# A hybrid decoder layer on eight cores: the samples' state scan reordered, and the first phase joined to the mixer

## What was changed

Seven things change. (1) In the scan the state products of sequence b are issued first, into banks 0 to 3. (2) The state is cast to bfloat16 by GpSimd and turned in bfloat16, in two banks. (3) The product of the carried state with C is made per sequence with 4 columns, copied out by ScalarE, and all of it is turned back after the loop; the mask of C goes. (4) Rows of the state are 1 KB in the load and the store, and VectorE combines 256 columns at a time. (5) The gating after the loop goes to GpSimd, and the scaling is in halves. (6) Five loads of the second FFN's weights move from sequences 1 to 9 to sequences 11 to 15. (7) The barrier "endA" goes; the mixer's first loads and constants are issued while the first FFN ends, and the last two transposed row tiles have buffers of their own.

```diff
             def to_rows(b):
-                Sb = Q["S0"][b % 3]
-                pe.wait_ge(*S0d[b % 3].at(b))
-                for hq in range(4):
-                    p = hbank(("stt", b, hq), ACTd)
-                    for hi in range(4):
-                        ins = pe.transpose(p[:, hi * 128:(hi + 1) * 128], Sb[:, 4 * hq + hi, :], ID[:, :])
-                    ins.then_inc(*PEd.up(("sttp", b, hq)))
+                pe.wait_ge(*PLd.at("sbf", b))
+                for half in range(2):
+                    bank(4 + half, (ACTd, ("stt", b, half)))
+                    for ci in range(8):
+                        hc = 8 * half + ci
+                        ins = pe.transpose(BANKB[4 + half][:, ci * 128:(ci + 1) * 128], Q["SBF"][b % 2][:, hc * 128:(hc + 1) * 128], IDB[:, :])
+                    ins.then_inc(*PEd.up(("sttp", b, half)))
...
+            def carried_y(b):
+                p = hbank(("yot", b), ACTd)
+                pe.wait_ge(*ACTd.at("stt", b, 1))
+                for hc in range(16):
+                    ins = pe.matmul(p[:, hc * 4:(hc + 1) * 4], Q["STT"][b % 2][:, hc * 128:(hc + 1) * 128],
+                                    CTs[:, hc // 2, :].rearrange("p (t b) -> p t b", b=nq)[:, :, b], start=True, stop=True)
+                ins.then_inc(*PEd.up(("yo", b)))
...
             for b in range(nq):
-                if b + 1 < nq:
-                    to_rows(b + 1)
+                new_state(b)
                 if b % 2 == 0:
                     within(b // 2)
                 else:
                     within_y(b // 2)
                 for n, what, q in carried(b):
                     turn_out(n, what, q)
-                new_state(b)
-            pe.wait_ge(*DVEd.at("syn"))
+                carried_y(b)
+                if b + 1 < nq:
+                    to_rows(b + 1)
+            pe.wait_ge(*ACTd.at("yot", nq - 1))
+            for q in range(4):
+                p = bank(q, (DVEd, ("st1", 2 * q + 1)))
+                for hi in range(4):
+                    ins = pe.transpose(p[0:P, hi * 128:(hi + 1) * 128], Q["YOT"][:, 4 * q + hi, :], ID[:, :])
+                ins.then_inc(*PEd.up(("yor", q)))
...
# VectorE, the combine
-                for hc in range(16):
-                    if hc % 4 == 0:
-                        v.wait_ge(*PEd.at("stp", b, hc // 4))
+                for g in range(8):
+                    if g % 2 == 0:
+                        v.wait_ge(*PEd.at("stp", b, g // 2))
...
# GpSimd
+        for b in range(16):
+            g.wait_ge(*S0d[b % 3].at(b))
+            if b >= 2:
+                g.wait_ge(*PEd.at("sttp", b - 2, 1))
+            g.tensor_copy(Q["SBF"][b % 2], Q["S0"][b % 3].rearrange("p a b -> p (a b)")).then_inc(*PLd.up(("sbf", b)))
...
# SyncE, the loads and stores
-            q.dma_start(out=Q["S0"][b % 3], in_=sss[b].rearrange("(hc q) n -> q hc n", q=128)).then_inc(*S0d[b % 3].up((b,)))
+            if b >= 3:
+                q.wait_ge(*PLd.at("sbf", b - 3))
+            q.dma_start(out=Q["S0"][b % 3].rearrange("p (g r) n -> p g (r n)", r=2), in_=sss[b].rearrange("(g q r) n -> q g (r n)", q=128, r=2)).then_inc(*S0d[b % 3].up((b,)))
...
         for b in range(16):
+            q.wait_ge(*DVEd.at("sst", b, 7))
+            q.dma_start(out=o_sss[b]...).then_inc(*SOd[b % 2].up((b,)))
+            if b + 3 < 16:
+                s0_load(b + 3)
             for n, what, c in carried(b):
                 row_out(n, what, c)
-            q.wait_ge(*DVEd.at("sst", b, 15))
-            q.dma_start(out=o_sss[b]...).then_inc(*SOd[b % 2].up((b,)))
-            if b + 3 < 16:
-                s0_load(b + 3)
-            if b % 2 and b < 10:
-                gu_load(b // 2)
+            if b >= 11:
+                gu_load(b - 11)
...
# every engine, between the first FFN and the mixer
-        PEd.mark("endA")
-        all_done(pe, "endA")
...
# SyncE: issued before the last stores of the first FFN
+        def mixer_first():
+
+            q.wait_ge(*PEd.at("dn", 0, 16, 1))
+            q.wait_ge(*XMd.at(3))
+            xn_load(PT[0])
+            for c0, n, buf in ((C_PTRI, 128, TRI), (C_PSA, 128, SAM), (C_IND, 64, IND)):
+                q.dma_start(out=buf, in_=consts_d[:, c0:c0 + n]).then_inc(*CST2d.up())
+            q.dma_start(out=PF, in_=pf_d).then_inc(*CST2d.up())
...
+            q.wait_ge(*MCd[10].at("dt"))
+            q.dma_start(out=WDT, in_=DTW).then_inc(*CST2d.up(("const2",)))
```

More of the change, by code:

```diff
@@ L188, in build @@
     UR = [a.get([128, 2048], BF16) for _ in range(5)]
+    XMOL = [Arena(a.off + 2048 * j).get([128, 1024], BF16) for j in range(2)]
     XNT1, YRG1, YST1 = a.get([128, 8, 512], BF16), a.get([128, 8, 512], BF16), a.get([128, 16, 512], BF16)
@@ L264, in build @@
     Q["BM"] = [a.get([128, 1024], BF16) for _ in range(2)]
-    Q["CTM"] = [a.get([128, 8, 64], BF16) for _ in range(2)]
     Q["CBS"] = [a.get([128, 64]) for _ in range(2)]
@@ L271, in build @@
     Q["GS"] = a.get([128, 8])
+    Q["SBF"] = [SBF0, a.get([128, 2048], BF16)]
+    a = Arena(40960, 45056)
+    Q["YOT"] = a.get([128, 16, 64])
     STRI, SSA_, SNEG, SSEL = (SC[:, 0:64], SC[:, C_SSA - C_STRI:C_SSA - C_STRI + 64],
@@ L329, in build @@
     WGUd = [Progress(nc, "gate_up_full%d" % j, table, 16) for j in range(11)]
-    WDd = [Progress(nc, "down_full%d" % j, table, 16) for j in range(11)]
+    WDd = [Progress(nc, "down_full_then_cast%d" % j, table, 16) for j in range(11)]
     WGU2d = [Progress(nc, "gate_up2_full%d" % j, table, 16) for j in range(11)]
@@ L334, in build @@
     MCd = [Progress(nc, "merge_cast%d" % j, table, 16) for j in range(11)]
-    FCd = [Progress(nc, "ffn_cast%d" % j, table, 16) for j in range(22)]
+    FCd = [Progress(nc, "ffn_cast%d" % j, table, 16) for j in range(11)]
     URd = [Progress(nc, "unit_full%d" % j, table, 16) for j in range(5)]
@@ L362, in build, with xm_of @@
     ROd = [Progress(nc, "row_out%d" % i, table, 16) for i in range(4)]
+    def xm_of(r):
+        return XMOL[r.i - 15] if r.i >= 15 else XMO
     def row_of(ph, r):
@@ L408, in hbank @@
         def hbank(key, eng):
-            b = 4 + high[0] % 4
+            b = 6 + high[0] % 2
             high[0] += 1
@@ L549, in seg @@
             p = bank(4, (ACTd, ("l", v, s)))
+            if v == 0 and s == 0:
+                pe.wait_ge(*DVEd.at("setupB"))
             if g == 0 and s == 0:
@@ L561, in rgate_a @@
             pa = pbank(("pa", v), ACTd)
+            if v == 0:
+                pe.wait_ge(*RGWd.at("rgw"))
             pe.wait_ge(*PLd.at("xcb", v))
@@ L819, in within_y @@
                 ins.then_inc(*PEd.up(("syp", g)))
-            def new_state(b):
[L822 to L830, removed]
+            def carried_y(b):
[5 more added lines that the diff above has]
+                ins.then_inc(*PEd.up(("yo", b)))
+            def new_state(b):
+                pe.wait_ge(*DVEd.at("sbm", b))
                 if b == 0:
                     pe.wait_ge(*DVEd.at("sxdd"))
+                xdd = Q["XDD"][0:P, :].rearrange("p (g q r) -> p g r q", g=8, r=2)
                 for hq in range(4):
-                    p = hbank(("stp", b, hq), DVEd)
+                    p = bank(hq, (DVEd, ("sst", b, 2 * hq + 1)))
                     for hi in range(4):
                         hc = 4 * hq + hi
-                        ins = pe.matmul(p[:, hi * 128:(hi + 1) * 128], Q["XDD"][0:P, hc * 128:(hc + 1) * 128], Q["BM"][b % 2][0:P, (hc // 2) * 128:(hc // 2 + 1) * 128],
+                        ins = pe.matmul(p[:, hi * 128:(hi + 1) * 128], xdd[:, hc // 2, hc % 2, :], Q["BM"][b % 2][0:P, (hc // 2) * 128:(hc // 2 + 1) * 128],
                                         start=True, stop=True)
@@ L930, in ev_m @@
                 a.wait_ge(*PEd.at("xmp", r.i))
-                if r.i:
+                if 0 < r.i < 15:
                     a.wait_ge(*XMd.at(r.i - 1))
-                a.activation(out=XMO[:, :].rearrange("p (c t) -> p c t", c=8)[:, :, 0:r.P],
+                a.activation(out=xm_of(r).rearrange("p (c t) -> p c t", c=8)[:, :, 0:r.P],
                              in_=BANKB[7].rearrange("p (c t) -> p c t", c=8)[:, :, 0:r.P], func=AF.Copy).then_inc(*ACTd.up(("xmt", r.i)))
@@ L1179, in mixer @@
                 t, g = UNITS[u] if u is not None else (None, None)
+                if i == 1:
+                    for j in range(2):
+                        a.wait_ge(*XOd[j].at(0, 16 - (16 + j) % 2))
                 if v is not None:
@@ L1282, in to_rows, with carried_y @@
             def to_rows(b):
-                for hq in range(4):
-                    a.wait_ge(*PEd.at("sttp", b, hq))
+                for half in range(2):
+                    a.wait_ge(*PEd.at("sttp", b, half))
                     if b >= 2:
                         a.wait_ge(*PEd.at("yo", b - 2))
-                    a.activation(out=Q["STT"][b % 2][:, hq * 512:(hq + 1) * 512], in_=where("stt", b, hq)[:, :], func=AF.Copy).then_inc(*ACTd.up(("took", "stt", b, hq)))
```

(72 more changed lines are left out.)

53 lines of the change are left out of this document (22 added, 31 removed).

## The computation

```python
def layer(x, ...):                      # prompts: 2048 rows per core; samples: 64 rows per core
    x = x + 0.5 * rmsnorm(swiglu(rmsnorm(x, n1), wg1, wu1, wd1), n1p)      # first FFN
    mix, new = mixer(rmsnorm(x, nm), ...)
    x = x + rmsnorm(mix, nmp)
    x = x + 0.5 * rmsnorm(swiglu(rmsnorm(x, n2), wg2, wu2, wd2), n2p)      # second FFN

def ssd_scan(x, dt, A, B, C, h0):       # 32 heads of 64, 8 groups, state 128; h0 float32
    acs = cumsum(dt * A)
    y_diag = (C B^T masked, decayed) x
    chunk_states = einsum(B, decay * dt, x)
    final = exp(acs[-1]) * h0 + chunk_states          # per sequence, 1 MB of float32
    y_off = einsum(C, h0) * exp(acs)
    y = y_diag + y_off
# then y + D*x, * silu(z), grouped rmsnorm over 256, projection and merge with the RG-LRU branch
```

## Where the time went without the edit

| | value |
|---|---|
| time, median of 3 | 2811.57 us (2808.58 to 2819.94) |
| the profiled execution's own time | 2811.85 us |
| its span, slowest core | 2810.8 us (cores 2778.0 to 2810.8) |
| busy: PE, DVE, ACT, POOL | 82%, 51%, 46%, 29% |
| DVE combine-type operation of 128x512 (L1433) | 751 ns |
| POOL operation of 128x256 float32 (L1988) | 747 ns |
| DMA over the span | 356.19 MB, mean 127 GB/s |

### Its profile

The page is one execution under the profiler, slowest core; times in us unless marked ns, Lnnn a source line. Parts: engine busy times, 40 slices in busy tenths (PEclk is TensorE's granted clock), DMA queues, the critical chain, the costliest instruction groups (busy, mean ns, idle before and its releaser), DMA issues.

```text
span 2810.8 us, 49025 instructions; the slowest of 8 cores (2778.0 to 2810.8 us)
## 1 busy us (share of the span) xinstructions
PE 2297.6 (82%) x14378; PEld 1219.8 (43%) x14378; DVE 1440.9 (51%) x2398; ACT 1290.2 (46%) x2394; POOL 808.2 (29%) x1469
## 2 busy tenths in 40 slices
PE   5789896975777799888998899868476459999998
PEld 3334443433444455444554455434254334444444
DVE  1122322124888888787788778853454512222312
ACT  2122322124777777676776677765432222222211
POOL 5211212023755455534444344532200000000100
PEclk9989998987988999989998999989777669999999
DMA  9965645377976455634334532355479671110201
GB/s 177 174 108 80 118 73 99 52 120 134 150 121 147 94 132 151 166 103 157 121 125 130 173 111 103 124 185 203 156 228 223 192 276 56 61 60 31 94 9 53
DMA packets 287375, 356.19 MB, mean 127 GB/s; under 512 B 125686, under 2 KB 221950, under 8 KB 280540
## 3 DMA queue, kind: packets, MB, share of 16 engines
q1 hardware_dynamic: 130460, 288.49, 31.1%
q0 software_dynamic: 156656, 64.56, 21.1%
HBM read 366.25 MB, written 98.04 MB: 165 GB/s over the span
## 4 chain that ended last, share of the span: by engine, by line
PE 46%; DVE 17%; DMA 11%; issue 11%; ACT 9%; POOL 3%; SPq 1%; DVEq 1%; ACTq 0%; another core or an unknown queue 0%; POOLq 0%
PE bank L455 9%; PE bank L458 9%; PE bank L483 6%; PE bank L503 5%; DVE arena L1433 4%; PE bank L674 2%; DVE arena L1480 2%; PE bank L646 2%; DMA arena<-wd 2%; DMA arena<-sss 2%; DVE arena L1696 1%; ACT arena L1119 1%; DMA arena<-xp 1%; DMA xms<-arena 1%; PE bank L656 1%
## 5 line engine op out<-in xcount | busy, mean ns | idle before, releaser
L1433 DVE SCALAR_TENSOR_TENSOR arena<-arena 128x512 f32<-128x512 f32 (+1 forms) x600 | 450.7, 751 | 91.5 <-ACT arena L1019 23.1
L503 PE MATMUL bank<-arena 128*128 128x512 bf16 (+1 forms) x1920 | 416.8, 367 | 71.9 <-POOL arena L1936 31.2
L1404 DVE TENSOR_TENSOR arena<-arena,bank 128x512 bf16<-128x512 f32 x176 | 120.8, 688 | 526.4 <-PE bank L458 492.1
L455 PE MATMUL bank<-arena 128*128 128x512 bf16 x1408 | 343.9, 388 | 35.0 <-DVE arena L1404 11.0
L483 PE MATMUL bank<-arena 128*128 128x512 bf16 (+1 forms) x1496 | 334.9, 382 | 21.0 <-DMA arena<-wd 21.0
L458 PE MATMUL bank<-arena 128*128 128x512 bf16 x1408 | 334.6, 381 | 0.0
L957 ACT ACTIVATE arena<-bank 128x512 f32<-128x512 f32 x176 | 104.5, 597 | 480.5 <-PE bank L455 480.5
L503 PEld LDWEIGHTS bank<-arena 128*128 128x128 bf16 x1920 | 167.5, 103 | 255.4 <-issue 122.7
L483 PEld LDWEIGHTS bank<-arena 128*128 128x128 bf16 (+1 forms) x1496 | 145.7, 99 | 195.4 <-issue 30.1
L455 PEld LDWEIGHTS bank<-arena 128*128 128x128 bf16 x1408 | 135.9, 99 | 199.0 <-issue 53.1
L458 PEld LDWEIGHTS bank<-arena 128*128 128x128 bf16 x1408 | 138.7, 99 | 169.4 <-issue 6.5
(11 more groups left out here) (246 smaller groups left out, 3942.7 us busy)
## 6 DMA issues: line engine op xcount, KB each, us to landing
arena<-uscr SPq DMA_DIRECT2D x160, 512.0 KB, 5.5
arena<-mscr SPq DMA_DIRECT2D x40, 1280.0 KB, 8.4
arena<-x SPq DMA_DIRECT2D x46, 512.0 KB, 4.3
x<-arena SPq DMA_DIRECT2D x32, 512.0 KB, 6.3
o_sss<-arena SPq DMA_DIRECT2D x16, 1024.0 KB, 6.9
arena<-xp SPq DMA_DIRECT2D x30, 512.0 KB, 5.0
uscr<-win POOLq DMA_DIRECT2D x48, 256.0 KB, 7.0
arena<-w2s SPq DMA_DIRECT2D x22, 512.0 KB, 12.3
```

Source lines behind the costliest of these rows:

```text
L455: ins = pe.matmul(pg[:, :], F["WG"][j][:, k, o:o + 128], F["XNT"][:, k, :], start=k == 0, stop=k == 7)
L503: ins = pe.matmul(p[:, 0:t.T], slot[:, k * 256 + off:k * 256 + off + 128], X[:, k, 0:t.T], start=k == 0, stop=k == 7)
L1404: v.tensor_tensor(out=F["HT"][:, fc, :], in0=F["SG"][fc % 2], in1=BANK[2 * (fc % 2) + 1][:, :], op=ALU.mult).then_inc(*DVEd.up(("ht", ph, ...
L1433: v.scalar_tensor_tensor(out=xc[:, 0:T_], in0=wk[:, kk * sh:kk * sh + T_], scalar=PF[:, base + kk:base + kk + 1], in1=xc[:, 0:T_], op0=ALU ...
```

## Timing with the edit

Faster: a run takes 2.6% less time than it did.

The kernel after took 2742.97 us in the median, against 2815.76 us of the kernel before beside it: the ratio is 0.9743, with a 95% interval of 0.9715 to 0.9771, some 73 us less. In some executions one die ran slower; the ratios leave these out.

The account below looks back on a forecast made before the run. The prediction took the seam's wait and a ring of turnings, products and combines over banks in the scan as bounds: 2811.6 - 23 (seam) - 35 (scan) + 6 (tail) = 2759.6, say 2758 us, range 2730 to 2785.

Parts of the forecast that it names:

- the scan: Samples' scan, about 180 us for 16 sequences: 11.2 us each expected to fall to 9, about 35 us saved.
- the seam: After the first FFN: of TensorE's 31.2 us wait for the mixer's first unit, 8 us stay, so 23 us saved.
- The scan's ring: In the samples' scan, fp32 turnings, state products and combines wait in a circle for banks; products' own banks open it.
- The bound by the DMA engines: In the scan, 2 MB per sequence at a DMA share near 0.85 would take 8 to 9 us with larger packets.
- Engine costs: In the scan per sequence: 256-column combines 480 ns each, 3.8 us; GpSimd's cast at most 6 us; TensorE 7 us.
- The tail: After the scan loop: turning back and scaling the sum, plus five late weight loads delaying the merge, give back 6 us.
- The other side: Shared HBM bandwidth holds the scan without gain; late weight loads cost 30 us beyond the seam's gain: about 2827; slower, chance 0.02.

## Review

### Why the prediction was right, and where it was not

**The main cause.** Of the 70.0 us by which the mean span fell, 51.4 us come from the samples' scan (173.2 to 121.8 us), and the largest part of those from TensorE's order: products of a sequence no longer stand behind the turning (transposition) of the next state. Moving only the turning in the kernel before, behind the products, brought the scan to 145.0 us (-28.2). Putting the old order back in the kernel after, with everything else kept, brought it to 159.1 us (+37.3). In the old order the combine of a sequence waited, through TensorE's queue, for the landing of the next state, and each load was issued after a combine, so that three state buffers worked as two: the chain of the kernel before, on its slowest core, shows a load of about 10 us in every two sequences. In the first of these runs the granted clock was also higher, 0.78 to 0.88 against 0.72 to 0.78, so the 28.2 us include what the clock gave back.

The rest of the scan's gain needs the other parts. Products in banks of their own are worth 23.1 us in the new order and nothing in the old one (158.8 us without them against 159.1 with them); the bfloat16 turning is worth 12.4, the wider combine 5.2, the rows of 1 KB 3.1 us, each undone by itself. These overlap and do not add up. Two parts were not undone by themselves, and their worth is not shown. The product of the carried state with 4 columns takes 0.6 us of TensorE per sequence where the masked one took 1.6. And the moved weight loads left 34.3 MB to the scan on the slowest core, where the old kernel with the new order moved 36.9 MB with its DMA engines 92% busy; at 276 GB/s the difference is worth about 10 us, an estimate from these rows.

**Direction and time.** 2758 us was forecast, in 2730 to 2785, and 2743.0 us measured. The place of the gain was read rightly (scan and seam, little given back), the sizes only in part: the scan gave 16.4 us more than forecast and the seam 6.9 less, which cancel in part. The direction was right although the reason was not, because the change moved the order and the banks together. The banks, which the forecast's reason rested on, gave nothing as long as the order was the old one.

**The scan's ring: the step that failed.** The prediction said that turnings waited for banks that combines had to free, and put the gain at 35 us by taking 9 us per sequence for granted afterwards. The link that counted was the landing of the next state. A row of the profile before named both: it put 26.3 us of the turning's waits down to the load and 12.5 to the combine, and the prediction took the smaller for the cause. By the landings in the trace it was smaller still: 44.5 of the 51.7 us of these waits ended 0.24 us after a state had landed; over eight cores 40.1 us did so in the mean and 5.5 us did not. With the old order and the old banks in the kernel after, the turnings waited 34.0 us for states just landed and cast, and 0.6 us for combined banks. The step after the change was about 7.9 us (121.8 us, less a last combine of 3.2, over 15), not 9.

**The bound by the DMA engines.** It said that 2 MB per sequence would take 8 to 9 us "near a share of 0.85". The engines went to a share of 0.99 and 279 GB/s. Nor was it the size of the rows: with 512-byte rows they carried 276 GB/s. The Trainium skill's page "DMA: Bandwidth & Descriptors" (Specifications) gives 512 B as the smallest transfer for full rate. The two rates here agree. A share of 0.85 held idle time between dependent loads and was not a ceiling.

**Engine costs.** The 480 ns taken for a combine of 256 columns was 476 ns, but combines overlap: sixteen narrow ones took 4.2 us and not 5.5, eight wide ones 3.2 and not 3.8. The cast, bounded at 6 us, took 2.17 us. TensorE's 7 us of work per sequence came out at 6.1 to 6.6 us (31.1 to 33.5 of 40 us, by the step of 7.9), at a lower clock than the 0.73 that was assumed: 0.50 to 0.54 on the slowest core.

**What sets the step now** is open. Within one execution of the kernel after, two cores differ in clock and not in time, each over its own scan (core 1 first, then core 3; the columns are window and length, busy time of TensorE, its weight load, VectorE, ScalarE and GpSimd, clock, DMA share, GB/s):

```profile
2012.00:2133.00 121.00, 88.36 (x895) 66.14 (x892) 71.72 (x171) 52.15 (x85) 26.73 (x14) 0.65 1.01 286
2016.00:2137.00 121.00, 98.42 (x896) 72.99 (x895) 71.52 (x171) 52.00 (x85) 26.72 (x14) 0.54 0.96 286
```

Core 1 needed 10 us less of TensorE and scanned in 120.7 us, core 3 in 120.4. So the lower clock did not visibly cost time here. The equal rate at a share near 1 speaks for the DMA engines, and core 1's chain in 2035 to 2130 us holds the store of a state (14.7%) and SyncE's issuing (15.4%); no run tested it.

**The seam.** 23 us were forecast, 16.1 came. The term that was mis-sized is what stays of the wait behind the barrier: 8 us of setup and cast were expected. In the mean of eight cores 32.1 us of waiting became 17.8 us, and these end with the last constant, the dt weights, and not with setup and cast. The loads assumed to run underneath were issued after the end of the first FFN and stood in one queue, where four activation loads took 13.7 us to issue. Putting the constants first changed nothing (34.3 us of seam against 33.5), since then the activations came last.

**The tail.** 6 us were forecast to be given back, 4.9 were. On the slowest core of each kernel the time from the start of the last combine to the first product of the samples' merge grew from 17.8 to 20.6 us, and that from the merge's first to its last product from 17.6 to 22.6 us, of which TensorE's waits for the merge's weights are 1.3 and 3.8 us. Whether the late weight loads caused this was not tested.

**The other side.** A scan held by shared memory bandwidth, with no gain, did not come about: the rate rose from 220 to 279 GB/s.

### What to carry to other kernels

In an in-order queue look at what an instruction stands behind, not only at what it waits for: work whose inputs have landed belongs ahead of work on data still in flight, or the combine that frees a buffer inherits the next load's latency and one buffer of the pool is lost. Here three state buffers worked as two, and a sequence took 10.6 us with the old order put back and 7.9 with the new. When a row names two releasers, follow the chain from load to load before choosing between them, and compare the ends of the waits with the landings: a wait of 4 us that a row gave to VectorE ended 0.24 us after a load. A part's worth depends on the others: banks of their own were worth nothing in the old order and 23 us in the new. And a wait is ended by whatever comes last: putting the constants ahead of the activations in one full queue left the seam as long as it was.

### What was not expected of the hardware

Rows of 512 bytes and of 1 KB moved 276 and 279 GB/s with the engines 97.4 and 99.2% busy on that queue. A packet was busy for 47 and 60 ns (share x 16 engines x 80 us over 26256 and 21259 packets), at 837 and 1045 bytes per packet on average (21.98 and 22.22 MB): 0.057 ns per byte both times, so here the time followed the bytes and not the number of packets. It was not fixed either: with loads further apart, in the run with order and banks undone, packets of 1009 bytes took 52 ns on the same measure (68.6%, 16854 packets, 17.00 MB), 0.052 ns per byte.

With the state turned in float32 TensorE was granted 0.74 of full clock on the slowest core, and with the bfloat16 turning 0.50 to 0.54. How long it was busy did not decide it: in stretches of 40 us these were 26 to 33 us busy with float32 and 31 to 33.5 with bfloat16, and with the bfloat16 turning in the old order TensorE was busy for only 24 to 27 us and granted 0.50. Nor did the cores of one kernel agree: in 2060 to 2130 us those of the kernel after were granted 0.50 to 0.70. Which work decided that was not isolated.

DMA issue itself can block: four loads of 256 KB took 13.7 us on the SyncE queue, where a like set of four took 6.0 us in the kernel before and a single load in these stretches mostly took about 0.4 us. In both stretches the mean share of the DMA engines was above 0.8.
